# Gated linear attention on one core: the norm's sums of squares, root and reciprocal with one token per partition, spread by a matmul

**Trace summary.** The page is one execution under the profiler, slowest core; times in us unless marked ns, Lnnn a source line. Parts: engine busy times, 40 slices in busy tenths (PEclk is TensorE's granted clock), DMA queues, the critical chain, the costliest instruction groups (busy, mean ns, idle before and its releaser), DMA issues. The chain is left out here.

```text
span 4033.5 us, 46516 instructions
## 1 busy us (share of the span) xinstructions
PE 3711.6 (92%) x18762; PEld 2891.9 (72%) x18762; DVE 1188.2 (29%) x2551; ACT 738.1 (18%) x1504; POOL 286.7 (7%) x396
## 2 busy tenths in 40 slices
PE   6898797989789999999988987989887999999999
PEld 5766664755468887888877666656555788878887
DVE  4715614557300011000055165135662000110001
ACT  2313222146100000000032132221651000000000
POOL 0000011024200000000000000110342000000000
PEclk9999888989889999999999998889898999999999
DMA  3120253120532221122121103522216222211121
GB/s 138 45 81 29 80 163 115 68 100 1 178 126 74 73 84 63 63 73 89 37 98 65 63 26 107 167 84 74 95 35 196 95 81 66 84 63 63 63 99 37
DMA packets 222166, 336.94 MB, mean 84 GB/s; under 512 B 56614, under 2 KB 122386, under 8 KB 217210
## 3 DMA queue, kind: packets, MB, share of 16 engines
q1 hardware_dynamic: 204474, 281.91, 21.5%
q0 software_dynamic: 8064, 43.00, 3.1%
q10 hardware_dynamic: 9408, 8.98, 0.7%
HBM read 313.50 MB, written 37.10 MB: 87 GB/s over the span
## 5 line engine op out<-in xcount | busy, mean ns | idle before, releaser
L367 PE MATMUL pair<-hT,ring 128*128 128x260 f32 (+1 forms) x6464 | 1455.9, 387 | 61.6 <-PEq L1283 25.2
L367 PEld LDWEIGHTS pair<-hT,ring 128*128 128x128 f32 (+1 forms) x6464 | 1235.5, 191 | 269.4 <-issue 72.1
L382 PE MATMUL pair<-ring,hT 128*128 128x512 f32 (+2 forms) x800 | 310.6, 554 | 4.9 <-PEq L1126 4.9
L2460 PE MATMUL pair<-arena,ring 128*128 128x260 f32 x1408 | 309.1, 383 | 1.8 <-DVE arena L2486 1.8
L2460 PEld LDWEIGHTS pair<-arena,ring 128*128 128x128 f32 x1408 | 267.4, 190 | 43.5 <-DVE arena L2486 2.5
L382 PEld LDWEIGHTS pair<-ring,hT 128*128 128x128 f32 (+1 forms) x800 | 151.5, 211 | 152.0 <-issue 151.4
L2418 DVE TENSOR_TENSOR arena<-pair,arena 128x520 f32<-128x520 f32 x48 | 33.6, 700 | 626.2 <-PE pair L367 626.2
L2486 DVE TENSOR_TENSOR arena<-pair,arena 128x520 f32<-128x520 f32 x44 | 30.8, 700 | 582.4 <-PE pair L367 582.4
L1982 POOL TENSOR_SCALAR arena<-arena 128x128 f32<-128x128 f32 (+3 forms) x256 | 153.3, 615 | 505.9 <-DVE arena L1941 505.9
L1393 PE MATMUL pair<-arena 128*128 128x512 f32 (+1 forms) x320 | 154.9, 570 | 9.4 <-DVE arena L1506 9.4
L816 PE MATMUL pair<-hT,ring 128*128 128x260 f32 x512 | 136.5, 414 | 25.9 <-DVE ocT L1072 25.9
(11 more groups left out here) (348 smaller groups left out, 3939.2 us busy)
## 6 DMA issues: line engine op xcount, KB each, us to landing
ring<-in_w_in_dram SPq DMA_DIRECT2D x38, 2048.0 KB, 8.3
ring<-in_w_ffn_gate_dram SPq DMA_DIRECT2D x10, 2048.0 KB, 7.8
ring<-in_w_ffn_up_dram SPq DMA_DIRECT2D x10, 2048.0 KB, 7.8
ring<-in_w_ffn_down_dram SPq DMA_DIRECT2D x8, 2048.0 KB, 8.3
out_s_win_kv_dram<-in_cache_win_kv_dram SPq DMA_DIRECT2D x2, 8176.0 KB
arena<-in_cache_slc_kv_dram SPq DMA_DIRECT2D x88, 128.0 KB, 2.4
ring<-in_cache_slc_kv_dram SPq DMA_DIRECT2D x84, 128.0 KB, 2.2
ring<-in_w_in_dram SPq DMA_DIRECT2D x64, 128.0 KB, 2.8
```

The lines of the kernel that those rows point to most:

```text
L367: last = pe.matmul(pair[o][0:m, half, 0:HA], lhs(k), rhs[:, k, half * HA:(half + 1) * HA], start=(k == 0), stop=(k == nk - 1))
L382: last = pe.matmul(big[0:rows, 0:w], hT[:, k, tt * P:tt * P + rows], slab[:, k, 0:w], start=(k == 0), stop=(k == KT - 1))
L2460: last = pe.matmul(pair[m][:, half, 0:HA], w[:, k, m * P:(m + 1) * P], FA[:, r + k, half * HA:(half + 1) * HA], start=(r + k == 0), stop=( ...
```

**Timings so far.**

| what | value |
|---|---|
| median of 3 runs | 4037.97 us (4036.47 to 4040.57) |
| the profiled execution's own time | 4035.18 us |
| its span in the profile | 4033.5 us |
| TensorE (matmul) busy | 3711.6 us, 92% |
| VectorE busy | 1188.2 us, 29% |
| ScalarE busy | 738.1 us, 18% |
| mean granted clock of TensorE | 0.947 |

**Reference program.**

```python
def rms_norm(x, g):
    xf = x.astype(jnp.float32)
    y = xf * lax.rsqrt(jnp.mean(xf * xf, axis=-1, keepdims=True) + EPS)
    return (y * g.astype(jnp.float32)).astype(x.dtype)

# in layer_forward:
    o, s_new = gla_recurrent(q, k, v, log_g.reshape(B, T, GLA_HEADS, GLA_DK), s0)
    o_b = rms_norm(o, lw['gla_norm']).reshape(B, T, GLA_HEADS * GLA_DV).astype(x.dtype) * jax.nn.silu(g_r)
```

**Modification.** ScalarE writes the squares of the two banks into two other buffers (`KKT`, `MS1`) and then copies the banks themselves into `OSQ`; the odd gate projections wait for that copy (`gl_osq`) and no longer for the normalized output. The sums of squares are formed with the squares as the stationary operand and one column of ones as the moving one: 128 tokens on the partitions, four columns for the four groups of tokens. Mean, root and reciprocal work on these 128x4 elements (`RS`). `spread_roots` brings the reciprocal roots back to all partitions, by four products of a column repeated 128 times with the identity. VectorE then multiplies `OSQ` by gain and spread root (`normed`), one round ahead of the multiplication by the gate (`gated_output`).

```diff
@@ -742,6 +742,7 @@
         KP = [sp1.take(T)]
         AA = [sp1.take(T)]
         EB = sp1.take(GH, NT)
+        RS = sp1.take(2, NT)
         oc1 = Space(OCF)
         NZ = oc1.take(GH * TA)
         oc1.at = 0
@@ -810,7 +811,7 @@
                     wait_proj_bank(pe, key)
 
                     if m >= 2:
-                        pe.wait_ge(sem("gl_out" if m % 2 else "gl_s"), m // 2)
+                        pe.wait_ge(sem("gl_osq" if m % 2 else "gl_s"), m // 2)
                     for half in range(2):
                         for k in range(KT):
                             last = pe.matmul(pair[proj_pair(key)][:, half, 0:HA], gr[0][:, k, m % 4 * P:(m % 4 + 1) * P],
@@ -865,9 +866,22 @@
                     last.then_inc(sem("gl_o"), 1)
 
                 def square_sums(h):
+
                     pe.wait_ge(sem("gl_osq"), h + 1)
-                    for vh in range(2):
-                        last = pe.matmul(bank[7], ones, OSQ[vh], start=(vh == 0), stop=(vh == 1))
+                    if h:
+                        pe.wait_ge(sem("gl_out"), h)
+                    for c_ in range(NT):
+                        for vh in range(2):
+                            last = pe.matmul(bank[7][:, c_:c_ + 1], (KKT, MS1)[vh][:, c_ * P:(c_ + 1) * P], ones[:, 0:1],
+                                             start=(vh == 0), stop=(vh == 1))
+                    last.then_inc(sem("gl_osum"), 1)
+
+                def spread_roots(h):
+
+                    pe.wait_ge(sem("gl_oms"), 2 * h + 2)
+                    for c_ in range(NT):
+                        last = pe.matmul(bank[7][:, c_ * P:(c_ + 1) * P],
+                                         RS[:, 1, c_:c_ + 1].to_broadcast([P, P]), ident, start=True, stop=True)
                     last.then_inc(sem("gl_osum"), 1)
 
 
@@ -878,6 +892,8 @@
                             outputs(h - 1)
                         if i == 2 and h:
                             square_sums(h - 1)
+                        if i == 4 and h:
+                            spread_roots(h - 1)
                         if i == 3:
                             turn_keys(h)
                         if i % 4 == 0:
@@ -890,6 +906,7 @@
                             chunk_updates(h)
                 outputs(GH - 1)
                 square_sums(GH - 1)
+                spread_roots(GH - 1)
 
             @block.scalar
             def _(act):
@@ -930,8 +947,12 @@
 
                 def squares(h):
                     act.wait_ge(sem("gl_o"), h + 1)
+                    if h:
+                        act.wait_ge(sem("gl_out"), h)
                     for vh in range(2):
-                        last = act.activation(OSQ[vh], bank[vh], ACT.Square)
+                        own.tick(act.activation((KKT, MS1)[vh], bank[vh], ACT.Square))
+                    for vh in range(2):
+                        last = act.activation(OSQ[vh], bank[vh], ACT.Copy)
                         if vh == 0:
                             own.tick(last)
                     last.then_inc(sem("gl_osq"), 1)
@@ -943,8 +964,8 @@
                     act.activation(QE, GB[:, h, 0:T], ACT.Exp).then_inc(sem("gl_ew"), 1)
 
                 def root_and_gate(h):
-                    act.wait_ge(sem("gl_oms"), h + 1)
-                    act.activation(MS1, MS1, ACT.Sqrt).then_inc(sem("gl_ort"), 1)
+                    act.wait_ge(sem("gl_oms"), 2 * h + 1)
+                    act.activation(RS[:, 0, :], RS[:, 0, :], ACT.Sqrt).then_inc(sem("gl_ort"), 1)
                     act.wait_ge(sem("proj_read_act"), act_before(("gr", 2 * h + 1)) + 1)
                     o = obT[:, 2 * h:2 * h + 2, :]
                     act.activation(o, o, ACT.Silu).then_inc(sem("gl_silu"), 1)
@@ -965,6 +986,8 @@
                         if i == 4:
                             output_gate(2 * h)
                             act.wait_ge(sem("gl_kt"), h + 1)
+                            if h:
+                                act.wait_ge(sem("gl_osum"), 2 * h - 1)
                             act.activation(KKT, bank[6], ACT.Copy).then_inc(sem("gl_kts"), 1)
                 output_gate(2 * GH - 1)
                 squares(GH - 1)
@@ -1062,25 +1085,28 @@
                     last.then_inc(sem("gl_s"), 1)
 
                 def mean_squares(h):
-                    dve.wait_ge(sem("gl_osum"), h + 1)
-                    dve.tensor_scalar(MS1, bank[7], 1.0 / DV, EPS, ALU.mult, ALU.add).then_inc(sem("gl_oms"), 1)
+                    dve.wait_ge(sem("gl_osum"), 2 * h + 1)
+                    dve.tensor_scalar(RS[:, 0, :], bank[7][:, 0:NT], 1.0 / DV, EPS, ALU.mult, ALU.add
+                                      ).then_inc(sem("gl_oms"), 1)
+
+                def roots(h):
+                    dve.wait_ge(sem("gl_ort"), h + 1)
+                    dve.reciprocal(RS[:, 1, :], RS[:, 0, :]).then_inc(sem("gl_oms"), 1)
+
+                def normed(h):
+
+                    dve.wait_ge(sem("gl_osum"), 2 * h + 2)
+                    for vh in range(2):
+                        own(dve.scalar_tensor_tensor(OSQ[vh], OSQ[vh], par[:, PR["gno"] + vh:PR["gno"] + vh + 1],
+                                                     bank[7], ALU.mult, ALU.mult))
 
                 def gated_output(h):
-                    dve.wait_ge(sem("gl_ort"), h + 1)
-                    own(dve.reciprocal(MS1, MS1))
-                    for vh in range(2):
-                        last = dve.scalar_tensor_tensor(OSQ[vh], bank[vh], par[:, PR["gno"] + vh:PR["gno"] + vh + 1],
-                                                        MS1, ALU.mult, ALU.mult)
-                        if vh == 0:
-                            own.tick(last)
-                    last.then_inc(sem("gl_out"), 1)
                     dve.wait_ge(sem("gl_silu"), h + 1)
-                    own.wait()
                     o = obT[:, 2 * h, 0:T]
                     own(dve.tensor_tensor(o, o, OSQ[0], ALU.mult))
+                    o = obT[:, 2 * h + 1, 0:T]
+                    dve.tensor_tensor(o, o, OSQ[1], ALU.mult).then_inc(sem("gl_out"), 1)
                     dve.wait_ge(sem("gl_out"), h + 1)
-                    o = obT[:, 2 * h + 1, 0:T]
-                    own(dve.tensor_tensor(o, o, OSQ[1], ALU.mult))
 
                 diff(0, 0)
                 for h in range(GH):
@@ -1104,13 +1130,19 @@
                             decayed(h)
                             if h:
                                 mean_squares(h - 1)
+                        if i == 3 and h:
+                            roots(h - 1)
                         if i == 4 and h:
+                            normed(h - 1)
+                        if i == 5 and h:
                             gated_output(h - 1)
                         if i == 6:
                             states(h)
                 merge(GH - 1, NLV - 1)
                 merge(GH - 1, NLV)
                 mean_squares(GH - 1)
+                roots(GH - 1)
+                normed(GH - 1)
                 gated_output(GH - 1)
 
 
```

**Outcome.** Run time went down by 0.88%.

The changed kernel took 4001.86 us (median, 3995.06 to 4007.07) against 4036.77 us before (4035.49 to 4040.57): ratio 0.9912, 95% interval 0.99 to 0.9923, some 35 us faster. The profiled execution is the longest of its kernel, 4007.07 us, with a span of 4005.4 us; so the two profiled spans (4033.5 and 4005.4 us) lie only 28.1 us apart.

A forecast was written before the change was run, and what follows sets the result against it. The prediction took the prompt's gated linear attention to be bound by a VectorE-ScalarE-VectorE-TensorE chain whose TensorE filler stops. Six heads at 4.5 us (27 us) plus 3 us after the last heads gave 30 us less: 4008 us, between 3995 and 4022.

The forecast's parts named there:

- main mechanism: Prompt's gated linear attention: TensorE's filler, the second gate projection, stops six times, 25.9 us, mostly behind VectorE's 3.33 us reciprocal.
- The wait for the banks: Heads 1 to 3, both layers: second gate projection waits until VectorE has normalized the previous head, 25.9 us in all.
- early release: Banks freed as soon as ScalarE has copied them; two added copies, like two squares of 1.08 us together.
- That the wait only moves: Next head's scores come as late as now, clock still falls, ending near 4040 us; same 0.05, slower 0.03.
- The clock: After 4.31 us of idleness, the next eight gate matmuls take 3.45 us instead of 1.92, at a lowered clock.
- A head: Heads 1 to 3 of either layer: 4.5 us kept of a 5.8 us stop, six times, 27 us.
- new idleness: Next scores stand behind VectorE's normalization, which waits for four spreading products: about 1 us of idleness left.
- the spread: Four spreading products on TensorE, priced like four score products, 1.05 us.
- the earlier root: Root ready sooner in each head, so a little time comes back; no size given.
- After the last head: Serial part: some 4 us go; 1.08, 1.05 and about 0.4 us come; 1.5 us less, twice: 3 us.
- The sum: Whole kernel: 27 us from the heads and 3 us after the last heads, 30 us.

**Why the prediction was right.**

The forecast was 4008 us, in a range of 3995 to 4022, and 4001.86 us was measured, against 4036.77 us before. Its direction and its main mechanism held. Several terms were mis-sized and offset each other in part, and it named as part of the cure a step that is no cure by itself.

**The main cause.** VectorE's reciprocal of 128x512 elements took 3.33 us and now takes 0.16 us on 128x4. TensorE stood behind it six times (in heads 1 to 3 of two layers, where the head before is normalized), and the barrier at the end of the block twice more. With that one instruction cut to four columns in the kernel before, and nothing else altered (508 columns stay uninverted), the kernel took 4012.69 us against 4037.18, and TensorE's wait for the banks fell from 25.9 to 6.9 us; of the 14.8 us that the change takes from three heads of layer 0, this alone took 12.2. The remaining 2.6 us belong to the rest of the change and are not split further. On the same 512 columns VectorE's plain products took 0.68 us, a fifth of the reciprocal. The Trainium skill, "VectorE: DVE Perf Modes", section "First, the fixed hardware budget", says that the reciprocal runs as an iterated divide with a repeat count of 8; the trace agrees that it costs several times a product.

**The wait for the banks.** The prediction said that the filling work stops because the second gate projection waits for VectorE to empty its banks, and named their early release by ScalarE's copies beside the shorter reciprocal, without a price of its own. The wait was as described; the release is no cure by itself. With the release and the copies alone, and the norm left wide, the kernel took 4047.23 us, 10 us longer than before (ratio 1.0026, 1.0016 to 1.0037): TensorE stopped 5.36 us at the next scores, which need VectorE too, behind the same reciprocal. With the release taken back out of the changed kernel three heads took 96.66 us and not 95.81, and the kernel 4007.86 us and not 4001.86. That the wait only moves is the danger that the prediction named; it came true where the release was made without the shorter reciprocal.

**The clock.** The prediction took 1.5 us a stop for gate matmuls at a lowered clock (eight in 3.45 us instead of 1.92). That was read at the mildest of the six stops. At the other five the eight took 3.67 to 3.81 us, at a granted clock of 0.50 to 0.51, the level of 1.2 GHz, and at four of them the scores behind took up to 1.65 us instead of 1.05. In head 3 of layer 1 of the kernel before:

```profile
2453.61 3.81 PE L816 MATMUL pair<-hT,ring 128*128 128x260 f32 x8 [4.32 <-DVE ocT L1072]
2457.21 1.65 PE L833 MATMUL pair<-arena 128*128 128x128 f32 x8
```

In the stretch of three heads the granted clock was 0.92 before and 1.00 after. With TensorE's wait filled by four idle products, and the wait left as long as it was, three heads took 107.89 us instead of 110.57, at a clock of 1.00. The Trainium skill, "TensorE: Matmul & The Clock Gate", section "What's actually happening", says that the array's clock follows how busy TensorE has been; the filled wait agrees. So with the wait kept, the clock is worth 2.7 us of the 14.8, or 0.9 us a head and not 1.5: the faster gate matmuls were followed by a wait of 0.86 us for the next scores. The other 12.1 us did not come without shortening VectorE's work.

**A head.** 4.5 us were forecast; 4.4, 5.0 and 5.3 us came in layer 0 and 4.7, 5.1 and 5.4 us in layer 1 (14.8 and 15.2 us for three). The 4.5 is not added up from rows: a stop of 5.8 us, less 1 us of new idleness and 1.05 us for the spread, leaves 3.75, so some 0.75 us had to come back from the earlier root. In head 1 of layer 0, the head on which the stop was read, the idleness was 1.43 us, so that step was too good; but the two waits for scores ahead of the spread shrank as well, from 0.46 and 1.13 us to none and 0.70. In the kernel before VectorE waited 2.28 us for the exponential behind the root, after it 1.77 us. In the other heads the stop itself cost more than 5.8 us. So these errors offset each other, and that the sum came so close is partly luck.

**After the last head.** 1.5 us a layer was forecast, 0.8 us measured (10.37 us instead of 11.19). The mis-sized term is the spread: priced at 1.05 us by four score products, it measured 1.06 us inside the heads but 2.08 us here, at the lower clock: the granted clock was 1.00 under the sums before it and 0.50 under the spread, and TensorE had idled 2.15 us ahead of the sums and 0.70 us ahead of the spread:

```profile
458.71 1.95 PE L875 MATMUL pair<-con,ocT 128*128 128x1 f32 x16 [2.15 <-ACT ocT L955]
...
461.36 2.08 PE L883 MATMUL pair<-con,arena 128*128 128x128 f32 x8 [0.70 <-DVE arena L1094]
```

With the reciprocal alone cut to four columns in the kernel before, this part took 8.85 us. Most of what the shorter reciprocal saves here goes back into the copies and the spread.

**The sum.** Heads and tails give 31.6 us by the trace, against 30 forecast; the medians differ by 35 us and the two profiled spans by 28.1. The difference between these is not settled: one stretch with the same instructions took 207.5 us in the one trace and 210.2 us in the other.

**What to carry to other kernels.**

When an engine waits for a buffer, look at what the releasing engine does next: if the waiting engine needs that engine again within a few instructions, freeing the buffer early only moves the wait, and it is the long instruction in front of both that has to go. A reciprocal of values that repeat over the partitions is worth taking once for each value, even if spreading it back costs a few products. It pays where the long instruction holds up a busy engine (some 5 us a head here); in a serial stretch the copies and the spread eat most of it (0.8 us of gain instead of 2.3). Price a TensorE instruction after a wait at the clock that it will find there, not at that of the busy stretch.

**What the hardware showed beyond that.**

Idle products shortened the kernel: four of 128x128 by 128x512 put into the wait, 3.60 us each time, and the median fell from 4037.18 to 4026.72 us (ratio 0.9979, 0.997 to 0.9988). And eight products with a single moving column took 1.84 us where two of 512 columns took 1.88, so the narrow sums of squares saved TensorE next to nothing (each product shows as two records; before, then after):

```profile
366.19 1.88 PE L870 MATMUL pair<-ocT,con 128*128 128x512 f32 x4
```

```profile
365.87 1.84 PE L875 MATMUL pair<-con,ocT 128*128 128x1 f32 x16
```
